# Seven expert passes in place of eight in a fused two-layer block

## What was changed

Each layer has seven passes. Pass 0 is as before. Pass 1 takes four experts with 32 places each, those of ranks 7 to 10; it has twice the weights of another pass, so its matrix halves take two slots each. Ranks 0, 1, 2 have 96 places and are paired with 13, 12, 11 (32 places); ranks 3 to 6 have 64 places each, in two passes. Before, ranks 0 to 3 had 96 places, ranks 4 to 9 had 64 and ranks 10 to 13 had 32. Every expert's weights are still loaded once. On DVE the ranking stands ahead of the evacuation of pass 0's gathered rows instead of behind it. On PE the scatter of a pass is put in two halves, after the first and after the second half of the next pass's gate product, in every pass; before, it stood after the whole gate product, and in the last three passes ahead of it.

```diff
-NPAIR = NX // 2
+PASSES = (((0, 0, 1, 1), None), ((0, 1, 2, 3), (7, 8, 9, 10)), ((0, 0, 0, 1), (0, 13)), ((0, 0, 0, 1), (1, 12)),
+          ((0, 0, 0, 1), (2, 11)), ((0, 0, 1, 1), (3, 4)), ((0, 0, 1, 1), (5, 6)))
+NPASS = len(PASSES)
...
-    for i in range(NPAIR):
-        for e in range(2):
-            cap[2 + (i - 1 if e == 0 else NS - i) if i else e] = width(i, e)
+    for i in range(NPASS):
+        for e in range(experts(i)):
+            cap[2 + PASSES[i][1][e] if i else e] = width(i, e)
     put("cap", np.tile(cap, (P, 1)))
-    half = [p // QUAD < 2, p // QUAD >= 2, p // QUAD < 3, p // QUAD >= 3]
+    half = [p // QUAD < 2, p // QUAD >= 2, p // QUAD < 3, p // QUAD >= 3] + [p // QUAD == e for e in range(4)]
...
 def tiles(i):
 
-    return (0, 0, 0, 1) if 1 <= i <= 4 else (0, 0, 1, 1)
+    return PASSES[i][0]
+
+
+def experts(i):
+
+    return 1 + max(tiles(i))
...
-ITEMS = [kind + str(2 * i + e) for i in range(NPAIR) for kind in "gud" for e in range(2)]
+PARTS = [[(kind, i, m, g) for kind in "gud" for m in range(2) for g in range(experts(i) // 2)] for i in range(NPASS)]
+ITEMS = [item for part in PARTS for item in part]
...
-            return by_tile(ranked)[:, :, i - 1:NS - i + 1:NS - 2 * i + 1]
+            r = PASSES[i][1]
+            return by_tile(ranked)[:, :, r[0]:r[-1] + 1:r[1] - r[0]]
...
             def weights(l, i, kind, m):
 
-                arrived(l, kind + str(2 * i + m))
-                halves = slot_of(l, kind + str(2 * i + m))[:, :].rearrange("p (e n) -> p e n", e=2)
-                return [halves[:, e, :] for e in tiles(i)]
-
-            def half_used(l, i, kind, last):
-
-                last.then_inc(q["half_done"], 1)
-                used[l, kind + str(2 * i)] = ("half_done", n("half_done"))
-
-            def up(l, i, kind):
-
-                b = (act_job if kind == "g" else dve_job)(kind, l, i)
-                for k in range(KD):
-                    if k % 4 == 0:
-                        w = weights(l, i, kind, k // 4)
-                        if kind == "g":
-                            wait_drained("gather", l, i, k // 4)
+                halves = []
+                for g in range(experts(i) // 2):
+                    arrived(l, (kind, i, m, g))
+                    slot = slot_of(l, (kind, i, m, g))[:, :].rearrange("p (e n) -> p e n", e=2)
+                    halves += [slot[:, 0, :], slot[:, 1, :]]
+                return [halves[e] for e in tiles(i)]
+
+            def half_used(l, i, kind, m, mark):
+
+                for g in range(experts(i) // 2):
+                    used[l, (kind, i, m, g)] = mark
+
+            def up(l, i, kind, m):
+
+                if m == 0:
+                    (act_job if kind == "g" else dve_job)(kind, l, i)
+                b = bank_of[kind, l, i]
+                w = weights(l, i, kind, m)
+                if kind == "g":
+                    wait_drained("gather", l, i, m)
+                for k in range(4 * m, 4 * m + 4):
                     for j in range(4):
                         o = j * QUAD
                         last = mm(b[o:o + QUAD, :], xg[:, k, o:o + QUAD], w[j][:, (k % 4) * CH:(k % 4 + 1) * CH],
                                   start=(k == 0), stop=(k == KD - 1))
-                    if k == 3:
-                        half_used(l, i, kind, last)
-                last.then_inc(q["act_full" if kind == "g" else "dve_full"], 1)
-                used[l, kind + str(2 * i + 1)] = written[kind, l, i]
+                if m == 0:
+                    last.then_inc(q["half_done"], 1)
+                    half_used(l, i, kind, 0, ("half_done", n("half_done")))
+                else:
+                    last.then_inc(q["act_full" if kind == "g" else "dve_full"], 1)
+                    half_used(l, i, kind, 1, written[kind, l, i])
 
             def transpose(l, i):
 
@@ -643,19 +658,19 @@
                             last.then_inc(q["down_done"], 1)
                             n("down_done")
                     if m == 0:
-                        half_used(l, i, "d", last)
-                used[l, "d" + str(2 * i + 1)] = ("down_done", n.now("down_done"))
-
-            def scatter(l, i):
-
-                for h in range(2):
-                    pe.wait_ge(q["ysl_ready"], n("ysl_ready"))
-                    for t in range(TT):
-                        b = dve_job("scatter", l, i, t, h)
-                        for part in range(2):
-                            last = mm(b[:, :], selT[i % 2][:, t, :], ysp[:, part, h * CH:(h + 1) * CH],
-                                      start=(part == 0), stop=(part == 1))
-                        last.then_inc(q["dve_full"], 1)
+                        last.then_inc(q["half_done"], 1)
+                        half_used(l, i, "d", 0, ("half_done", n("half_done")))
+                half_used(l, i, "d", 1, ("down_done", n.now("down_done")))
+
+            def scatter(l, i, h):
+
+                pe.wait_ge(q["ysl_ready"], n("ysl_ready"))
+                for t in range(TT):
+                    b = dve_job("scatter", l, i, t, h)
+                    for part in range(2):
+                        last = mm(b[:, :], selT[i % 2][:, t, :], ysp[:, part, h * CH:(h + 1) * CH],
+                                  start=(part == 0), stop=(part == 1))
+                    last.then_inc(q["dve_full"], 1)
...
-                for i in range(NPAIR):
-                    if i == NPAIR - 1:
+                for i in range(NPASS):
+                    if i == NPASS - 1:
                         pe.wait_ge(q["routed"], l + 1)
                         full = pe.value_load(flag[0:1, 0:1], min_val=0, max_val=1)
                         with pe.If(full > 0):
                             dense_pass(l)
-                    late = i >= NPAIR - 3
-                    if not late:
-                        up(l, i, "g")
+                    up(l, i, "g", 0)
                     if i:
-                        scatter(l, i - 1)
+                        scatter(l, i - 1, 0)
+                    up(l, i, "g", 1)
+                    if i:
+                        scatter(l, i - 1, 1)
                     selection(l, i)
-                    if late:
-                        up(l, i, "g")
-                    up(l, i, "u")
-                    if i < NPAIR - 1:
+                    for m in range(2):
+                        up(l, i, "u", m)
+                    if i < NPASS - 1:
                         gather_rows(l, i + 1)
                     transpose(l, i)
-                    if i < NPAIR - 1:
+                    if i < NPASS - 1:
                         gather_columns(l, i + 1)
                     down(l, i)
-                scatter(l, NPAIR - 1)
+                for h in range(2):
+                    scatter(l, NPASS - 1, h)
...
-                for e in range(2):
+                for e in range(experts(i)):
                     w = width(i, e)
                     ins = V.tensor_tensor(sel[:, :, lo:lo + w], C("iota")[:, 0:w].unsqueeze(1).to_broadcast([P, TT, w]),
                                           key[:, :, e:e + 1].to_broadcast([P, TT, w]), ALU.is_equal)
-                    step(ins, "sel_ready" if e else "dve_steps")
+                    step(ins, "sel_ready" if e == experts(i) - 1 else "dve_steps")
...
-                at = 2 * (tiles(i).count(0) - 2)
-                do(V.tensor_tensor_reduce(out=wslot[:, 0:2], in0=b[:, TT * P:TT * P + 2], in1=C("half")[:, at:at + 2],
+                at, e = {2: 0, 3: 2, 1: 4}[tiles(i).count(0)], experts(i)
+                do(V.tensor_tensor_reduce(out=wslot[:, 0:e], in0=b[:, TT * P:TT * P + e], in1=C("half")[:, at:at + e],
                                           scale=1.0, scalar=0.0, op0=ALU.mult, op1=ALU.add,
-                                          accum_out=wslot[:, 2:3]), "dve_free")
+                                          accum_out=wslot[:, 4:5]), "dve_free")
...
                 select_tokens(0)
                 b = full()
                 do(V.tensor_copy(field("n"), b[:, 0:NX]), "dve_free")
+                ranking(field("n")[:, 2:NX].unsqueeze(1), 1, NS, "lowr", "sgt", "sge", field("at").unsqueeze(1))
+                perm = field("perm").rearrange("p (s e) -> p s e", s=NS)
+                do(V.tensor_tensor(perm, field("at").unsqueeze(1).to_broadcast([P, NS, NS]),
+                                   C("pos").unsqueeze(2).to_broadcast([P, NS, NS]), ALU.is_equal))
+
+                def in_order(values, out_):
+
+                    prod = field("sgt").rearrange("p (s e) -> p s e", s=NS)
+                    do(V.tensor_tensor(prod, perm, values.unsqueeze(1).to_broadcast([P, NS, NS]), ALU.mult))
+                    do(V.tensor_reduce(out_, prod, X, ALU.add))
+
+                in_order(C("expert"), field("id"))
+                do(V.tensor_copy(order[:, :], field("id")[0:1, :]), "order")
                 gather_rows(l, 0)
                 if l < L - 1:
                     mod_cols(l + 1, 1)
                 gather_columns(l, 0)
-
```

(51 more changed lines are left out.)

## What the kernel has to compute

```python
lg = (t @ rg_w + rg_b).astype(F32)                       # 4 groups
pg = jax.nn.softmax(lg, axis=-1)
g_star = jnp.argmax(lg, axis=-1)
pg_star = jnp.take_along_axis(pg, g_star[:, None], axis=1)
le = (jnp.einsum('td,gde->tge', t, re_w) + re_b).astype(F32)
le_star = jnp.take_along_axis(le, g_star[:, None, None], axis=1)[:, 0]
top_v, top_i = lax.top_k(le_star, MOE_TOPK)              # 2 of the group's 4 experts
pe = jax.nn.softmax(top_v, axis=-1)
...
for g in range(MOE_GROUPS):
    hid = jax.nn.silu(jnp.einsum('td,edf->tef', t, w_gate[g])) * jnp.einsum('td,edf->tef', t, w_up[g])
    y = y + jnp.einsum('tef,efd->td', hid * comb[:, g, :, None], w_down[g])
```

## Baseline

| | before |
|---|---|
| median of 3 runs | 895.46 us |
| the profiled execution, its span | 895.9 us, 894.1 us |
| PE busy | 811.3 us (91%) |
| DVE, ACT busy | 391.7 us, 233.9 us |
| read from device memory | 291.49 MB, 327 GB/s over the span |

### One profiled run, no edit

One profiled execution on the slowest core, in us unless ns is written; L12 is line 12 of the kernel. 1 busy time (PEld: TensorE's weight loads), 2 busy tenths in 40 slices (PEclk: granted clock), 3 DMA queues, 4 the chain that ended last, 5 costly groups with the idle time before them and its releaser, 6 DMA issues.

```text
span 894.1 us, 14047 instructions
## 1 busy us (share of the span) xinstructions
PE 811.3 (91%) x5680; PEld 428.6 (48%) x5680; DVE 391.7 (44%) x1005; ACT 233.9 (26%) x525; POOL 0.5 (0%) x5
## 2 busy tenths in 40 slices
PE   3599999997999999999869999899799999999984
PEld 0387864654443443343338786474434344334331
DVE  0368456746532332331233846684653233333123
ACT  1431175604121110111031107570412111111103
POOL 0000000000000000000000000000000000000000
PEclk9899999999899999999999999899989999999998
DMA  8999569944499999999997755970449999999992
GB/s 330 387 384 327 188 230 388 402 205 188 158 421 420 421 421 420 420 420 420 418 388 260 263 188 172 392 285 1 188 191 421 421 420 421 420 421 420 420 395 75
DMA packets 77215, 293.54 MB, mean 328 GB/s; under 512 B 4308, under 2 KB 14676, under 8 KB 52568
## 3 DMA queue, kind: packets, MB, share of 16 engines
q1 hardware_dynamic: 76992, 292.01, 82.9%
q10 hardware_dynamic: 152, 0.54, 0.2%
HBM read 291.49 MB, written 1.05 MB: 327 GB/s over the span
## 4 chain that ended last, share of the span: by engine, by line
PE 82%; ACT 6%; DVE 5%; SPq 3%; issue 2%; DMA 2%; DVEq 0%; ACTq 0%
PE bank L615 25%; PE bank L639 13%; PE bank L393 13%; PE bank L835 6%; PE bank L568 4%; PE bank L656 4%; PE bank L439 3%; PE bank L534 2%; PE bank L579 2%; PE bank L403 2%; DMA ring<-w_in_in 2%; PE bank L509 2%; SPq L1779 1%; PE bank L521 1%; PE bank L627 1%
## 5 line engine op out<-in xcount | busy, mean ns | idle before, releaser
L615 PE MATMUL bank<-ring,arena 128*32 128x512 f32 x2048 | 226.0, 595 | 1.9 <-DVE arena L1208 1.9
L615 PEld LDWEIGHTS bank<-ring,arena 128*32 128x32 f32 x2048 | 65.3, 110 | 145.5 <-issue 145.3
L393 PE MATMUL bank<-hT,ring 128*128 128x256 f32 x512 | 113.1, 380 | 1.9 <-DMA ring<-w_in_in 1.6
L639 PE MATMUL bank<-ring,hidT 128*32 128x512 f32 x1024 | 113.2, 594 | 1.4 <-ACT hidT L1012 1.4
L393 PEld LDWEIGHTS bank<-hT,ring 128*128 128x128 f32 x512 | 96.8, 190 | 20.3 <-issue 5.7
L439 PE MATMUL bank<-ring,scz 128*32 128x512 f32 x384 | 54.1, 687 | 20.8 <-DMA ring<-ada_w_in 20.8
L1376 DVE TENSOR_TENSOR arena<-bank,arena 128x512 f32<-128x512 f32 x16 | 11.1, 692 | 135.1 <-issue 85.8
L639 PEld LDWEIGHTS bank<-ring,hidT 128*32 128x32 f32 x1024 | 31.6, 110 | 70.5 <-issue 67.0
L1382 DVE SCALAR_TENSOR_TENSOR raw<-bank,wslot,grow 128x512 f32<-128x512 f32 x32 | 24.0, 751 | 90.9 <-PE bank L639 90.9
L1398 DVE TENSOR_TENSOR x<-bank,x 128x512 f32<-128x512 f32 x64 | 40.2, 685 | 50.1 <-PE bank L656 49.8
L835 PE MATMUL bank<-ring,yT 128*128 128x512 f32 x128 | 56.0, 593 | 0.0
(11 more groups left out here) (249 smaller groups left out, 859.5 us busy)
## 6 DMA issues: line engine op xcount, KB each, us to landing
ring<-moe_w_gate_in SPq DMA_DIRECT2D x64, 1024.0 KB, 16.0
ring<-moe_w_up_in SPq DMA_DIRECT2D x64, 1024.0 KB, 17.2
ring<-moe_w_down_in SPq DMA_DIRECT2D x64, 1024.0 KB, 15.0
ring<-ada_w_in SPq DMA_DIRECT2D x24, 2048.0 KB, 15.3
ring<-w_in_in SPq DMA_DIRECT2D x8, 2048.0 KB, 18.6
ring<-w_out_in SPq DMA_DIRECT2D x4, 2048.0 KB, 20.6
ring<-cmp_k_w_in SPq DMA_DIRECT2D x2, 2048.0 KB, 15.6
ring<-cmp_v_w_in SPq DMA_DIRECT2D x2, 2048.0 KB, 11.1
```

What stands on the lines that cost most here:

```text
L393: last = mm(b[:, at + i * S:at + (i + 1) * S], w[:, k, c0 + i * P:c0 + (i + 1) * P], hT[:, k, :], start=(k == 0), stop=(k == KD - 1))
L615: last = mm(b[o:o + QUAD, :], xg[:, k, o:o + QUAD], w[j][:, (k % 4) * CH:(k % 4 + 1) * CH], start=(k == 0), stop=(k == KD - 1))
L639: last = mm(opsum[h][o:o + QUAD, :], hidT[i % 2][:, at:at + QUAD], w[c][:, j * D + h * CH:j * D + (h + 1) * CH], start=(m == 0 and j == 0) ...
```

## Measured

The edit hardly moved the run time (-0.46%).

The changed kernel took 896.21 us (median of 12 runs, 892.02 to 898.40), the kernel before 900.5 us (12 runs in the same job, 895.11 to 904.3). The ratio is 0.9954, 95% interval 0.9934 to 0.9974: faster by 4.3 us where some 15 were forecast. No time of it shows the way for overfull experts. The profiled execution of before (895.9 us) is one of its fastest, so the two profiles stand closer together (spans 894.1 and 892.9 us) than the medians do.

The account below looks back on a forecast made before the run. PE and the weight stream were both taken as close to their limits, with the 420 GB/s stream the bound. Catching up gains 16.7 us, earlier ranking at most 1 us per layer, less about 2 us: about -15.5, 880 us, range 874 to 888.

Parts of the forecast that it names:

- the way for overfull experts: In a layer whose expert has more tokens than places, all experts run over all tokens: at least 240 us more.
- The stream can't be shortened: Expert weight loads: seven pairs at 30.0 us after layer 0's restart end near 446 us; layer 1's last slot near 870.
- PE ends each layer 8 to 9 us behind what the stream allows: Layer ends: less PE work lets PE catch up with the stream, gaining 8.1 + 8.6 = 16.7 us.
- A layer then ends 3.6 us after the last slot's landing: Layer ends: last down half lands, then 3.6 us of products; 450 instead of 458.6 us, 874 instead of 882.1.
- The earlier ranking gives at most 1 us per layer: Stream start: `order` comes earlier, but the first slot frees only after half of pass 0's gate product; at most 1 us.
- About 2 us are lost to the clock and to gaps in the four-expert pass: Charge against the gain: clock lost to PE's waits, and gaps where pass 1 needs two slots at once; about 2 us.
- The strongest way to the other side: Expert exceeding its reduced places (ranks 7 to 10: 32, rank 3: 64): at least 1,120 us in all; slower given 0.08.

## Review

### Why the prediction was wrong

The forecast was 880 us (874 to 888), 15.5 us less than the 895.46 us known of the kernel before at that time; the changed kernel took 896.21 us against 900.5 in the same job, 4.3 us less.

**Main cause: the dropped pass was not worth its time, because the weight stream, at 420 GB/s, allowed PE to come to a layer's last pass only about 2 us sooner than it did.** With eight passes kept and only the scatter split (and the ranking early), the kernel took 895.31 us, 0.9946 of before, against 896.21 us and 0.9954 for the change; with seven passes and the scatter left whole it took 893.96 us, 0.9942. The 36.5 us less that PE was busy became waits for `ring` slots. When a quarter of layer 1's expert bytes was not loaded, seven passes took 878.32 us and eight passes 901.29: there the pass is worth 23.0 us. The old kernel was not held by the stream: its PE waits for no expert slot, and fewer bytes alone brought it nothing. The two stood side by side.

- *The stream can't be shortened, and its last slot lands near 446 us in layer 0 and 870 us in layer 1.* The first half is right: in both kernels it takes 214 us from the load that restarts it (the layer's first load behind the ranking) to the last landing. The landings were put too early. The rate falls at about 871 us, but in the kernel before the last slot lands at 873.0 us, and in layer 0 at 449.9 us.
- *PE ends each layer 8 to 9 us behind what the stream allows, 8.6 + 8.1 = 16.7 us in all.* **This is the step that failed: the term was mis-sized.** The forecast took the end of PE's last product (458.6 and 882.1 us) less the landing of the last slot and 3.6 us of products behind it. With the true landings 3.9 and 3.0 us of it fall away. Most of the rest belongs to the branch and stays: with the flag's test and the branch left out of the kernel before, its passes took 4.2 us less in layer 0 and 3.2 us less in layer 1, and layer 0 ended 4.5 us after the last landing, less than 1 us more than the last half product takes. What dropping work could bring is how much later PE comes to the last pass than the stream allows. Counted from the load that restarts the stream, the last pass's first slot landed 189.0 us (layer 0) and 189.2 us (layer 1) later, and PE in the old kernel had finished the pass ahead at 190.8 and 191.4 us. Only these 1.8 and 2.2 us could be had, 4.0 us in all. The measured 4.3 us are close to it; the two profiled executions show 3.4 us counted from that load and 1.2 us in their spans, so the closeness of 4.0 and 4.3 is in part luck.
- *A layer then ends 3.6 us after the last slot's landing, at about 874 us in layer 1.* It ended at 880.9, 7.5 us after the landing at 873.4. From 848.4 us PE stands 4.2 us at the branch, and the first gate half behind the stop takes 5.34 us instead of 3.5. Without the test and the branch the changed kernel took 886.57 us, and layer 0's last half product did begin on the landing of its slot (449.01 us, end 452.7): the mechanism is right where no stop stands in the way. The stop was in the old kernel too, which took 888.04 us without it. The forecast charged it to what the change could win back and left it out of the changed kernel's end.
- *The earlier ranking gives at most 1 us per layer.* Right: 0.7 us in layer 0, since the first load waits for half a gate product; in layer 1 none was seen, as that product was slower (the next point). No run has the earlier ranking alone.
- *About 2 us are lost to the clock and to gaps in the four-expert pass.* Neither is shown. The stream had no gap (a DMA share of 1.01 from 700 to 740 us, beside a granted clock of 0.84). The first gate product of layer 1 took 9.79 us against 8.12 before, at 0.66 of the full clock between 655 and 660 us, but it also took 9.75 us in the eight passes with the split scatter and 8.77 us in other executions of seven and of eight passes, so nothing ties it to the dropped pass.
- *The strongest way to the other side, an expert with more tokens than its places.* It did not come about with these inputs.

"Runtime: NRT & Kernel Launch" of the Trainium skill, section "Instruction fetch mechanics", says that a taken branch to a target outside the fetched window stalls the engine for an instruction fetch; no run here shows whether the jump over the pass that is not run is such a branch. Between 848 and 855 us, around the 4.2 us stop, the queues q8 and q14, named "instruction", move three packets while the DMA engines are full, but they move 66 over the whole span. How much of the 4.2 us is a fetch and how much the read of the flag was not tried.

"Perfetto Trace Analysis" of the Trainium skill, section "Identifying the Most-Contended Engine", warns that matmul busy time does not measure how near PE is to its limit. This case agrees in that PE's 91% did not tell what its work was worth: 36.5 us of it went and 4.3 us were won. What told it was the stream's 420 GB/s in every full slice of the passes, with PE only 2 us behind it.

### What to carry to other kernels

When two resources are both nearly full, measure the slack of each at the entry of the last stage, not at its end: how long after that stage's first input has landed is the engine done with the stage ahead? Here that delay, 2 us per layer, was all that work removed ahead of that point could win, and everything behind it (a branch, a restart at a lower clock, one whole pass) stayed. A landing is read from the load's issue and its time to landing, not from where the rate falls. Before removing work from the engine, shorten the other resource on trial; if either trial moves the time little, as here with eight passes and a quarter fewer bytes (901.29 against 900.2 us) and with whole bytes and seven passes (893.96 against 899.96 us), the two are balanced and both must shrink.

### What the runs showed that was not expected

- The test of a flag and the jump over a pass that is never run cost 9.6 us in the changed kernel and 11.9 us in the one before (8.1 and 8.0 us between the profiled spans), for the two layers together, more than the whole change; in the trace each is a stop of PE of 4.2 to 4.4 us, and the granted clock was 0.83 from 850 to 860 us, in and behind the stop.
- The kernel before varied by 9 us from run to run (895.11 to 904.3), the eight passes with the split scatter only by 3.6 (893.79 to 897.43) and the eight passes without the branch by 2.3 (886.98 to 889.23, 4 runs). Part of it can be a last down product at the lower clock: 7.12 us in the profile of before, 8.81 us in layer 0 of the eight passes with the shorter stream, which are the same program up to there. That this is all of it was not tried.
